# First loads and roundings in another order, the last norm's vector loaded sooner, the last tile run by halves, both final roots together

### Which function is being tuned?

```python
def rms_norm_2(x, g):
    xf = x.astype(jnp.float32)
    y = xf * lax.rsqrt(jnp.mean(xf * xf, axis=-1, keepdims=True) + EPS)
    return (y * g.astype(jnp.float32)).astype(x.dtype)
...
def second_block(x, ...):
    cos, sin = rope_tables(x.shape[1])
    for l in range(DEPTH):
        x = x + 0.5 * swiglu_2(rms_norm_2(x, norm_ffn1[l]), w_ffn1_gate[l], w_ffn1_up[l], w_ffn1_down[l])
        x = x + hybrid_mixer(rms_norm_2(x, norm_mix[l]), ...)
        x = x + 0.5 * swiglu_2(rms_norm_2(x, norm_ffn2[l]), w_ffn2_gate[l], w_ffn2_up[l], w_ffn2_down[l])
    return rms_norm_2(x, norm_final)
```

### What was edited?

The sync queue loads slot 0, the left half of `x`, slot 1, the right half of `x`, then slots 2 to 5; identity and gains move to ScalarE's queue. TensorE waits for each half of `x` by itself, VectorE and ScalarE no longer wait for `x` directly. ScalarE rounds slot 0 ahead of the first norm and slots 1, 2, 3 between its parts; the rest of the constants is loaded behind it. `last_gain` is loaded once the last mixer is done, and not behind the last slot. In the last tail tile 1 runs one 512-column half after the other. VectorE multiplies each half by `last_gain` as soon as it is added, one chain of small operations computes the roots of both tiles, and the closing multiplication by the root is shared: left halves on VectorE, right halves on ScalarE, tile 1 first. The squares' elementwise output goes to `mix`.

```diff
@@ -335,8 +335,9 @@
             return mix[:, M2_[name]:M2_[name] + width]
 
 
+        s_x = [sem(f"x_loaded{half}") for half in range(2)]
         s_rest = sem("rest_of_con_loaded")
-        s_x, s_con, s_par, s_gain, s_out = sem("x_loaded"), sem("con_loaded"), sem("par_loaded"), sem("gain_loaded"), sem("out_stored")
+        s_con, s_par, s_gain, s_out = sem("con_loaded"), sem("par_loaded"), sem("gain_loaded"), sem("out_stored")
         s_raw = [sem(f"raw_loaded{i}") for i in range(RING)]
         hi_done = sem("hi_done")
         split_done = sem("split_done")
@@ -344,7 +345,6 @@
         bank_full = [sem(f"bank_full{b}") for b in range(8)]
         bank_read = [sem(f"bank_read{b}") for b in range(8)]
         sq_done = sem("sq_done")
-        xs_ready = sem("xs_ready")
         ones_set = sem("ones_set")
         thi_done = sem("thi_done")
         lower_done, summed, rooted_done = sem("lower_done"), sem("summed"), sem("rooted_done")
@@ -446,6 +446,7 @@
         y_sum = xs[:].rearrange("p t n -> p (t n)")[:, 0:1024]
         y_moba = xs[:].rearrange("p t n -> p (t n)")[:, 1024:2048]
 
+        last_gain = mix[:, SPARE:SPARE + D]
         layers = [Layer(l, blk) for blk in range(2) for l in range(DEPTH)]
         behind = dict(zip(range(len(layers)), layers[1:]))
 
@@ -469,9 +470,16 @@
             def layer(l, blk):
                 L = Layer(l, blk)
                 mixer = MIX2 if blk else MIX1
-                with sp.Fori(0, FFN_SLOTS // RING) as i:
+                begun = L.deep == 0
+                if begun:
                     for n in range(RING):
-                        load(L, n, i)
+                        load(L, n)
+                        if n < 2:
+                            half = slice(n * 512, n * 512 + 512)
+                            sp.dma_start(x[:, :, half], x_d[:, :, half]).then_inc(s_x[n], 16)
+                with sp.Fori(0, FFN_SLOTS // RING - begun) as i:
+                    for n in range(RING):
+                        load(L, n, i + begun)
                 row = snap(l + 0)
                 done = snap(L.slot0 + RING)
                 sp.wait_ge(slot_used, done)
@@ -482,6 +490,10 @@
                 with sp.Fori(0, FFN_SLOTS // RING) as i:
                     for n in range(RING):
                         load(L, FFN_SLOTS + mixer + n, i)
+                if L.deep == 2 * DEPTH - 1:
+                    mixed = snap(L.slot0 + FFN_SLOTS + mixer + RING)
+                    sp.wait_ge(slot_used, mixed)
+                    sp.dma_start(last_gain, last_gain_d).then_inc(s_par, 16)
                 row = snap(L.deep + 1)
                 b, k = L.bank(("norm", 2, KD // 2 - 1))
                 used = snap(k + 2)
@@ -491,19 +503,13 @@
             def last_uses(place):
                 return (sum(p % RING == place for p in positions(MIX1)) + sum(p % RING == place for p in positions(MIX2))) * DEPTH
 
-            sp.dma_start(x[:], x_d).then_inc(s_x, 16)
-            sp.dma_start(ident, con_d[:, 0:P]).then_inc(s_con, 16)
-            sp.dma_start(gain[:], gain_d[0]).then_inc(s_gain, 16)
             for blk in range(2):
                 for l in range(DEPTH):
                     layer(l, blk)
-            last = Layer(DEPTH, 1)
-            sp.wait_ge(slot_used, last.slot0 + RING)
-            sp.dma_start(mix[:, SPARE:SPARE + D], last_gain_d).then_inc(s_par, 16)
-            for T in range(NT):
+            for at, T in enumerate(reversed(range(NT))):
                 for half in range(2):
                     cols = slice(half * 512, half * 512 + 512)
-                    sp.wait_ge(xs_ready, 2 * T + half + 1)
+                    sp.wait_ge(ev(("left_ready", "right_ready")[half]), at + 1)
                     sp.dma_start(out_d[:, T, cols], xs[:, T, cols]).then_inc(s_out, 16)
             sp.wait_ge(s_out, 2 * NT * 16)
             sp.wait_ge(s_gain, 16 * (2 * DEPTH + 1))
@@ -642,18 +648,21 @@
             def last_tail(L, slots, acc):
 
                 last = slots[-1][0]
-                for T in range(NT):
-                    for n, ahi, alo, inputs_ready in slots:
-                        if T == 0:
-                            inputs_ready()
-                            wait_slot(L, n)
-                        for half in range(2):
-                            mm = acc_part(L, n, ahi, alo, acc, half, T, False, n == last)
-                        if T == NT - 1:
+                for n, ahi, alo, inputs_ready in slots:
+                    inputs_ready()
+                    wait_slot(L, n)
+                    for half in range(2):
+                        acc_part(L, n, ahi, alo, acc, half, 0, False, n == last)
+                for half in range(2):
+                    for n, ahi, alo, _ in slots:
+                        mm = acc_part(L, n, ahi, alo, acc, half, NT - 1, False, n == last)
+                        if half == 1:
                             mm.then_inc(slot_used, 1)
 
             def x_turned(L, w, half):
 
+                if L.deep + w == 0:
+                    pe.wait_ge(s_x[half], 16)
                 for T in range(NT):
                     updated(pe, L, w, T, half)
                 outs = [claim(pe, L, ("norm", w, j)) for j in (2 * half, 2 * half + 1)]
@@ -1200,7 +1209,6 @@
 
             pe.sem_inc(slot_used, RING)
             pe.wait_ge(s_con, 16)
-            pe.wait_ge(s_x, 16)
             pe.wait_ge(ones_set, 1)
             x_turned(layers[0], 0, 0)
             for at, L in enumerate(layers):
@@ -1245,12 +1253,18 @@
                 if w == 0:
                     act.wait_ge(s_gain, 16 * L.deep + 16)
                 upper_x(L, w, 0)
-                for n in soon:
+                for n in soon[0:1]:
                     split_hi(L, n)
                 squares(L, w, 0)
+                for n in soon[1:2]:
+                    split_hi(L, n)
                 upper_x(L, w, 1)
                 squares(L, w, 1)
+                for n in soon[2:]:
+                    split_hi(L, n)
                 split_hi(L, ffn_slot(L, w))
+                if L.deep + w == 0:
+                    nc.scalar.dma_start(con[:, P:CON_W], con_d[:, P:CON_W]).then_inc(s_rest, 16)
 
             def normalised(L):
 
@@ -1492,15 +1506,14 @@
                             act.wait_ge(ev("y_summed"), L.l * 2 + (j + 1))
                             upper(2 + j, 2 * j, psum(L, ("cmp_o", j))[:])
 
-            for n in range(AHEAD):
-                split_hi(Layer(0, 0), n)
-            nc.scalar.dma_start(con[:, P:CON_W], con_d[:, P:CON_W]).then_inc(s_rest, 16)
+            nc.scalar.dma_start(ident, con_d[:, 0:P]).then_inc(s_con, 16)
+            nc.scalar.dma_start(gain[:], gain_d[0]).then_inc(s_gain, 16)
             nc.scalar.preload_act_table_set("silu_and_others")
-            act.wait_ge(s_x, 16)
+            split_hi(layers[0], 0)
             own = Own(act, act_own)
             for at, L in enumerate(layers):
                 mixer = MIX2 if L.blk else MIX1
-                norm(L, 0, () if at == 0 else (AHEAD - 1,))
+                norm(L, 0, (1, 2, 3) if at == 0 else (AHEAD - 1,))
                 ffn(L, 0)
                 norm(L, 1, (FFN_SLOTS + AHEAD - 1,))
                 (first_mixer, second_mixer)[L.blk](L, own)
@@ -1512,7 +1525,10 @@
                     end = layers[-1]
                     wait_drained(act, end, ("acc", 1, T, half))
                     h, c = slice(half * 512, half * 512 + 512), P + NT * half + T
-                    nc.scalar.activation(xs[:, T, h], x[:, T, h], ACT.Square, scale=D ** -0.5, accum_out=stat[:, c:c + 1]).then_inc(sq_done, 1)
+                    nc.scalar.activation(mix[:, 4096 + 512 * (2 * T + half):4608 + 512 * (2 * T + half)], x[:, T, h], ACT.Square, scale=D ** -0.5, accum_out=stat[:, c:c + 1]).then_inc(sq_done, 1)
+            act.wait_ge(ev("last_root"), 1)
+            for T in reversed(range(NT)):
+                nc.scalar.activation(xs[:, T, 512:D], xs[:, T, 512:D], ACT.Copy, scale=stat[:, T:T + 1]).then_inc(ev("right_ready"), 1)
 
 
         @block.vector
@@ -1537,15 +1553,14 @@
                         own.link(ins)
                 return ins
 
-            def roots(own, squares_done, ready, scratch, tiles=range(NT)):
+            def roots(own, squares_done, ready):
 
                 dve.wait_ge(sq_done, squares_done)
-                n, first = len(tiles), tiles[0]
-                zero, v, t, vh = (scratch[:, 2 * i:2 * i + n] for i in range(4))
-                y = stat[:, first:first + n]
+                zero, v, t, vh = (bank[7][:, 2 * i:2 * i + NT] for i in range(4))
+                y = stat[:, 0:NT]
                 own.link(dve.memset(zero, 0.0))
-                for T in tiles:
-                    own.step(dve.scalar_tensor_tensor(v[:, T - first:T - first + 1], zero[:, 0:1], stat[:, P + T:P + T + 1], stat[:, P + NT + T:P + NT + T + 1],
+                for T in range(NT):
```

(32 more changed lines are left out.)

### Where does the old version spend its time?

The page is one execution under the profiler, slowest core; times in us unless marked ns, Lnnn a source line. Parts: engine busy times, 40 slices in busy tenths (PEclk is TensorE's granted clock), DMA queues, the critical chain, the costliest instruction groups (busy, mean ns, idle before and its releaser), DMA issues.

```text
span 2146.2 us, 36200 instructions
## 1 busy us (share of the span) xinstructions
PE 2106.1 (98%) x12792; PEld 1811.8 (84%) x12792; DVE 793.7 (37%) x1789; ACT 1073.0 (50%) x1808; POOL 1621.1 (76%) x686
## 2 busy tenths in 40 slices
PE   7999999999999999999999999999999999999997
PEld 6888988888888998888888887888888888788886
DVE  2223744223322555322322255532232225553223
ACT  5445535544544554554544464455454446445543
POOL 6888756888788865688788874678878887467885
PEclk9999999999999999999999999999999999999999
DMA  6555533555555553455555653445555565344552
GB/s 226 186 190 179 177 129 126 188 186 186 178 186 194 170 167 129 141 190 180 184 186 186 195 171 100 138 153 190 181 181 187 186 197 169 100 138 155 187 184 100
DMA packets 100741, 363.46 MB, mean 169 GB/s; under 512 B 11824, under 2 KB 12464, under 8 KB 100400
## 3 DMA queue, kind: packets, MB, share of 16 engines
q1 hardware_dynamic: 100512, 361.10, 51.6%
q10 hardware_dynamic: 144, 1.19, 0.1%
HBM read 361.20 MB, written 1.05 MB: 169 GB/s over the span
## 4 chain that ended last, share of the span: by engine, by line
PE 95%; DVE 2%; issue 2%; ACT 1%; POOL 0%; DMA 0%; DVEq 0%; ACTq 0%; POOLq 0%
PE twin L550 29%; PE twin L554 18%; PE twin L612 9%; PE twin L613 9%; PE twin L614 9%; PE twin L552 4%; PE twin L553 4%; PE twin L738 1%; PE twin L664 1%; PE twin L596 1%; PE twin L721 1%; PE twin L597 1%; PE twin L598 1%; PE twin L727 1%; PE twin L711 1%
## 5 line engine op out<-in xcount | busy, mean ns | idle before, releaser
L521 POOL TENSOR_TENSOR wlo<-raw,whi 128x1024 fp32r<-128x1024 f32 x682 | 1620.9, 2403 | 504.8 <-ACT whi L1218 504.4
L1218 ACT CAST whi<-raw 128x1024 fp32r<-128x1024 f32 x682 | 696.9, 1052 | 86.5 <-PE twin L554 29.3
L554 PE MATMUL twin<-turned,wlo 128*128 128x256 f32 x1968 | 549.6, 279 | 0.0
L550 PE MATMUL twin<-turned,whi 128*128 128x512 f32 x1344 | 474.0, 396 | 8.7 <-POOL wlo L521 8.7
L550 PE MATMUL twin<-early,whi 128*128 128x512 f32 x1344 | 479.5, 398 | 0.5
L554 PE MATMUL twin<-early,wlo 128*128 128x256 f32 x1536 | 431.0, 281 | 0.0
L1629 DVE TENSOR_TENSOR twin<-twin,mix 128x512 f32<-128x512 f32 x168 | 117.5, 699 | 756.8 <-ACT mix L1271 756.8
L554 PEld LDWEIGHTS twin<-turned,wlo 128*128 128x128 f32 x1968 | 372.8, 189 | 3.7
L1271 ACT COPY mix<-twin 128x512 f32<-128x512 f32 x168 | 98.6, 587 | 438.8 <-PE twin L554 438.8
L550 PEld LDWEIGHTS twin<-turned,whi 128*128 128x128 f32 x1344 | 252.9, 188 | 69.1 <-POOL wlo L521 9.1
L550 PEld LDWEIGHTS twin<-early,whi 128*128 128x128 f32 x1344 | 252.4, 188 | 65.3 <-issue 2.1
(11 more groups left out here) (283 smaller groups left out, 2205.9 us busy)
## 6 DMA issues: line engine op xcount, KB each, us to landing
raw<-in_w_dram SPq DMA_DIRECT2D x682, 512.0 KB, 3.3
con<-in_con_dram ACTq DMA_DIRECT2D x1, 1161.5 KB, 8.6
x<-in_x_dram SPq DMA_DIRECT2D x1, 1024.0 KB, 5.0
out_dram<-xs SPq DMA_DIRECT2D x4, 256.0 KB, 2.4
mix<-in_last_gain_dram SPq DMA_DIRECT2D x1, 512.0 KB, 3.5
par<-in_par_dram SPq DMA_DIRECT2D x2, 208.0 KB, 3.6
par<-in_par_dram SPq DMA_DIRECT2D x2, 154.0 KB, 3.4
gain<-in_gain_dram SPq DMA_DIRECT2D x5, 12.0 KB, 3.0
```

What stands on the lines that cost most here:

```text
L521: nc.gpsimd.tensor_tensor(wlo[:, place, :], raw[:, place, :], whi[:, place, :].bitcast(F32), ALU.subtract).then_inc(split_done, 1)
L550: pe.matmul(out, hi, both.rearrange("p c n -> p (c n)"), start=start and k == 0, stop=False, skip_group_check=True)
L554: mm = pe.matmul(out[:, 0:SEQ], lo, both[:, 0, :], start=False, stop=stop and k == KD - 1, skip_group_check=True)
L1218: nc.scalar.copy(whi[:, place, :], raw[:, place, :]).then_inc(hi_done, 1)
```

### How fast was the old version?

| what | value |
|---|---|
| time, median of 3 runs | 2147.86 us (2147.05 to 2148.23) |
| the profiled execution: its own time, its span | 2148.39 us, 2146.2 us |
| TensorE busy, mean granted clock | 2106.1 us (98% of the span), 0.998 |
| GpSimd, ScalarE, VectorE busy | 76%, 50%, 37% |
| chain of work that ended last | TensorE 95%, VectorE 2%, issue 2%, ScalarE 1% |
| one rounding of a slot (L1218, ScalarE), mean of 682 | 1052 ns |
| one remainder of a slot (L521, GpSimd), mean of 682 | 2403 ns |
| a slot's load, one output store of 256 KB: median from issue to landing | 3.3 us, 2.4 us |

### What was predicted before the run?

The prediction took TensorE, busy 98% of the span, as the bound, with time to win only at its idle ends: 2147.86 - 7.4 (start) - 5.0 (end) = 2135.5 us, range 2132.5 to 2138.8.

### Did it help?

New time over old: 0.9951, so close to no change.

The changed kernel takes 2137.32 us (median of five, 2136.32 to 2138.06), the kernel before 2147.86; the ratio is 0.9951, with a 95% interval of 0.9937 to 0.9966. It is 10.5 us faster; 2135.5 were forecast, with a range of 2132.5 to 2138.8.

The account below looks back on a forecast made before the run.

Parts of the forecast that it names:

- TensorE bounds the kernel, and only its idle ends can give time: Whole span: TensorE is busy 98%, so only the wait before its first weight product and the work behind its last can give time.
- The first product waits for ScalarE's roundings: Start: ScalarE split `x` only from 14.59 us, behind four roundings and their loads; the first product began at 16.60.
- Slot 0 and the left half of `x` are in by 5.8 us: Start: both loads, together 1 MB that took 5.0 us alone, should be in by about 5.8 us.
- the split fits beside rounding and remainder: Start: rounding (1.05) and remainder (2.4) end at about 9.2 us, with the left half's split fitting beside them.
- the first product comes at 9.2: 7.4 us: Start: the first product moves from 16.60 to about 9.2 us, which gives 7.4 us.
- The lead stays through the kernel: After the start: slots 1 to 3 follow at 2.4 us each on GpSimd, ahead of TensorE's need, so the lead should stay.
- At the end 6.0 us are won up to the last scaled half: End: two halves on ScalarE end at 2137.4 us where the last scaling ended at 2143.4, giving 6.0 us.
- 1 us goes back to stores that queue: 5.0 us: End: four stores leave nearly together and queue for about 1 us more, so 5.0 us remain.
- The sum: Whole kernel: 2147.86 less 7.4 at the start and 5.0 at the end gives 2135.5 us.
- The way to a slower kernel: Start: late loads and moved roundings make TensorE wait slot after slot, ending at about 2153 us; slower by over 0.2%: 0.01.
- the start's term: Start: the 7.4 us to be won by moving the first product from 16.60 to about 9.2 us.

### Why was the prediction right, but for the size of the start?

The main cause of the 10.5 us is two waits of in-order engines, one at each end, that held TensorE's first product and VectorE's last work. At the start ScalarE rounded four weight slots, each behind its load, and then loaded a table, before it split `x` for the first norm; at the end VectorE stood at the closing scale of tile 0, for a vector whose load was issued only at the last product, and tile 1 stood behind it. With the change the first product begins at 11.00 us and not at 16.60, and from the last product's end to the end of the span it takes 9.2 us and not 14.1. Between the ends little changed: first to last product took 2115.5 us before and 2115.1 after, and TensorE is busy 99% of the span now, 98% before.

Timeline of the kernel before: ScalarE's fourth rounding and what it ran behind it, ahead of the split of `x` at 14.59, and VectorE's wait of 3.51 us for the vector:

```profile
12.24 1.04 ACT L1218 CAST whi<-raw 128x1024 fp32r<-128x1024 f32 x1 [0.23 <-DMA raw<-in_w_dram]
...
13.30 1.28 ACT L1498 ACT_TABLE_LOAD   x1
...
2135.75 1.41 DVE L2183 SCALAR_TENSOR_TENSOR xs<-x,stat,mix 128x512 f32<-128x512 f32 x2 [3.51 <-DMA mix<-in_last_gain_dram]
```

- *TensorE bounds the kernel, and only its idle ends can give time.* Right. With the start alone changed the kernel took 2142.64 us, 5.8 less than before beside it, and its last product ended 6.5 us earlier.

- *The first product waits for ScalarE's roundings.* Right, but not the whole of it. Between the fourth rounding and the split of `x` ScalarE also loaded a table for 1.28 us (13.30 to 14.58), which the prediction does not name and the change moves ahead of the first rounding. With ScalarE's order changed, table load included, and the loads as before, the first product moved from 16.60 to 12.24 us (2138.38 us in all). With the loads and the table load moved and four roundings still ahead of the split it moved to 15.67 (2142.33 us; both kernels have the changed end). In that kernel the fourth rounding began 0.50 us later than before, so by its trace the 0.9 us come from the table load and not from the order of the loads; no run moves the table load alone. Once ScalarE's order was changed, the order of the loads moved the first product from 12.24 to 11.00 us, little more than the 0.84 us by which the same changed start differed between two traces.

- *Slot 0 and the left half of `x` are in by 5.8 us, the split fits beside rounding and remainder, and the first product comes at 9.2: 7.4 us.* This step failed. It took the 1 MB load's 5.0 us for two loads with others behind them. Slot 0 was better than that, with its remainder done at 7.88, but the half of `x` landed at 7.65, and the way from there through transposes and split took 3.35 us more, so the first product came at 11.00, for 5.6 us. By the time the half was reported, 1.73 MB had moved, against the 1.1 MB up to and with it. With every later load held back until the half had landed it came at 6.04 with 1.13 MB moved, close to the forecast 5.8. That points to the loads queued behind it. How much they cost is open: with only the start changed, the same order of loads put the half at 6.81, with 1.44 MB moved, and no run shows what set these two traces apart. The first product then came at 9.40, 3.36 us behind the half, so from 5.8 it would have come at 9.2 as forecast: the landing is what failed, and not the split. The time stayed the same at 2136.85 us, as the held loads were late in their turn and TensorE waited 1.03 us for the right half. The Trainium skill, DMA: Bandwidth & Descriptors, section Queues, rings and completion order, says that on a DMA engine a later data descriptor may finish its write before an earlier one, as data descriptors carry no barrier. The 0.6 MB of later loads agree with that, but do not show the order of single writes.

- *The lead stays through the kernel.* Right: 5.60 us at the first product, 6.05 at the last. The 0.45 us more come from the opening products: TensorE spaced its first wide products 0.64 us apart until 5.7 us after the first one before, and until 4.8 us after it now, and 0.35 us apart from then on. That much also comes and goes without the change: with the start as before and only the vector's load moved, the first product began at 17.02 and the last ended at 2132.17, 2115.15 us.

- *At the end 6.0 us are won up to the last scaled half, and 1 us goes back to stores that queue: 5.0 us.* Right, at 4.85. The last add begins 4.93 us sooner after the last product, from there to the last scaled half it is 1.08 us less (5.25 for 6.33), and the stores take 1.16 us more (3.95 for 2.79). The prediction names no row for its 1 us of stores. With the vector's load alone moved the kernel gained 3.6 us (2144.84), and tile 1 was added 1.5 us behind the last product, since tile 0's root and scale still stood in VectorE's queue. That moving those behind tile 1's adds gives the 1.5, and the halves, common roots and shared scale the 1.08, is read from the traces; no run tests them apart.

- *The sum.* 12.4 us were forecast, 10.5 measured: the start's term was 1.8 us too large at the first product, and the rest differs by tenths. *The way to a slower kernel*, TensorE waiting for slot after slot, did not come: its only waits in the first 27 us are the two below, from the view of waits of the changed kernel (us in total, times, longest).

```profile
PE twin L673 <- DMA x<-in_x_dram: 7.8, 1, 7.8
PE twin L556 <- DVE turned L1584: 1.2, 1, 1.2
```

### What carries over to other kernels?

Where one engine is busy nearly all the span, look at the microseconds before its first and behind its last instruction, and read everything that the in-order engines beside it do first, a table load too: here an engine that prepared four buffers before the one thing that was wanted cost more than the order of the loads. When a load's time is read from a trace, look at what was queued behind it; 5.0 us for 1 MB, when 1.20 MB had moved at its landing, did not hold when 1.73 MB had. And at the end, load early what the last step needs, put closing work of an early tile behind the last tile's critical operations, and count what stores that now leave together give back.

### What did the runs show of the hardware?

The half of `x`, a load of 512 KB, was under way 6.4 us as second of a queue with more behind it, 5.6 us with the same queue in another kernel, 4.8 us with nothing behind it, and 5.4 us at the head of the queue, each in one trace. A weight slot of 512 KB at the head took 3.7 us, and the median of all slots is 3.3 us. The same start moved by 0.84 us between two traces for this alone.

Loading a table took ScalarE 1.28 us, in the kernel before right ahead of the first split and in the changed kernel while it had no slot to round yet.

In the changed kernel the listed granted clock was 1.00, the level of 2.4 GHz, in the stretch from 11.0 to 13.5 us, ahead of which TensorE had only transposed for 1.94 us, although pairs of a 512- and a 256-column product were spaced 0.64 us there and 0.35 us later. 768 columns in 0.64 us is 1.2 columns per ns, which would fit the lower of the clock's two levels, 1.2 GHz; the column does not show that, and nothing here tells it from another cause.
